# Layer 1's input projection in one pass over its weight blocks instead of two half passes

## The chip, the cores and the metric

One Trainium2 chip; the same program runs on 8 cores, each with one sample of the batch. The metric is the device time of one execution in microseconds on the slowest core.

## The reference

Two layers of a diffusion backbone over 2048 latent tokens and 256 context tokens, model width 1024. Each layer: a token mixer and a gated ConvFFN.

```python
for l in range(DEPTH):                      # DEPTH = 2
    update_ctx = l < DEPTH - 1
    mod = silu(c) @ w_ada[l] + b_ada[l]     # six modulation vectors
    h  = rms_norm(x, g_pre_mix[l]) * (1 + sc1) + sh1
    q, k, v, cv, cgt, sb, scg, su = split(h @ w_in[l])
    a  = latent_window_attention(rope(q), rope(k), v, kc, vc, sink)   # band of 128, context keys, sink
    cf = silu(layer_norm(dwconv31(cv * sigmoid(cgt))))
    s  = sb * dwconv3(scg * su)
    y  = concat(rms_norm(a), rms_norm(cf), rms_norm(s)) @ w_out[l]
    x  = x + gt1 * rms_norm(y)
    h  = rms_norm(x, g_pre_ffn[l]) * (1 + sc2) + sh2
    gate, val = split(dwconv3(h @ w_up[l]))
    x  = x + gt2 * rms_norm((silu(gate) * val) @ w_down[l])
```

In layer 0 the context tokens go through all of it too; in layer 1 they only give keys and values.

## The kernel before, in words

Each core holds the normalised tokens of its sample transposed in SBUF (`HT`, 128 x 8 x 2304, bf16), as 18 tiles of 128 tokens in five groups: 0 to 3 are the latent tokens, 512 each, 4 is the context (256). Everything else shares one large buffer `BIG`, from which views are cut (`WIN` two weight buffers, `KT`, `QT`, `VT`, `UC`, `PP`, `WUP`, `WDN`, `GT` and so on); all of them read `BIG` in the profile. All products go to eight PSUM banks `psf0` to `psf7`.

**The input projection** (`proj`, L368). The weights of `w_in` come in eight blocks of 256 columns (`BLOCKS`, L30): two for the Conformer branch (`conf`), one `sb`, two `short`, one `kv`, two `qk`. A **job** is 8 matmuls of 128 x 512 (or 256 for the context) into one bank, for 128 columns of a block and one token group. After it ACT and DVE drain the bank: a gate and a product (`sig`/`su`, `uc`/`pp`), a plain copy (`sbs`, `v_copy`), or for q and k the rotary embedding (`rope`, L401): an ACT copy `qkb`, a DVE product `rotm0`, one matmul with the permutation (`rot`, operand `PERM` in the profile) into the same bank, a second DVE product `rotm1` that empties the bank, and an addition on GpSimd (POOL, `roped`). The projection is made in two halves of the tokens: half 0 goes over the eight blocks for groups 4, 0 and 1 with banks 0 to 4 in turn and scratch in `TMP`; half 1 goes over them again for groups 2 and 3 with banks 2 and 3 and scratch in `XN`. Each half loads all eight blocks (`win_loads`, L357, into two buffers in turn; a buffer is free when its last job is done).

**The mixer.** Between the halves `program` (L775) starts four more chains of work (`mixer`): `scores`/`values` (attention), `conf` (the 31-tap convolution as 31 matmuls with diagonal weights, `conv`, L546), `short` and `tail` (group norms `gnorm`, output projection `wo`, residual, norm and transposes of the FFN input). They go by tiles T = 0 to 3 of 512 tokens. An attention group (T, c) is five score steps S0 to S4 (each two heads), ten `exp` on ACT, five `pv` steps on PE, then `lden` (Ln, with `ESC`), `rden` and `za`. No score may be placed before the gate of half 1 of the second Conformer block is done (`("gated", l)`, L432), which keeps ACT's tables apart.

**Order.** Which instruction stands where on which engine is fixed at build time by `stage_order`: each chain is a generator that yields the engine and the events that its next step wants, and `weave` always places the step that by the planner's own costs could start first, with small offsets (`RANK`). On the chip each engine takes its steps in that order and waits on semaphores. DMAs of `win`, `wup`, `wdn`, `wout` and `wada` are issued by POOL in its order, those of token tiles by SP.

**Around the change.** The last products of layer 0 (`down`, half 1) run over the tiles 16, 17, 12 to 15, 9 to 11 (and 8 is loaded again), and each finished tile is normed (`norm`: `sq` on ACT, `ms` on DVE, `rstd` on POOL, `xn` on DVE) and, by groups, transposed by PE (operands `IDENT`, `XN`) and scaled into `HT` by ACT (`ht`), through banks 6 and 7 in turn. So token group 2 (tiles 8 to 11) is the last one ready when layer 1's projection begins. After the mixer the FFN goes over 22 weight pairs in two halves (`up`, three jobs of about 385 columns for gate and value each; three buffers `WUP`), then `down`. `wdn_loads` (L725) loads the 5.6 MB of `w_down` in two parts once `wo` of the last tile is done, after the product `gt` of pairs 2 and 5; `wup` of pair p waits until pair p - 3 is done.

## Time and profile before

| | us |
|---|---|
| median of 3 runs | 1993.66 |
| runs | 1989.08, 1993.66, 2023.97 |
| profiled execution, its own time | 1987.34 |
| its span on the slowest core (1) | 1985.8 |
| spans of the cores | 1964.2 to 1985.8 |
| busy: PE, DVE, ACT, POOL | 1792.3, 1116.1, 985.1, 613.0 |

The profile follows one execution on the core that took longest. Times count from its first instruction. "Idle before <- X" is the time that an engine stood idle before an instruction, and what released it. PEclk, the granted clock of PE, is 1.00 at 2.4 GHz. Nearly all matmuls share the helper line L985, so they are told apart by operands and place.

### The profile page before, as it was taken

The numbers are of one execution on the slowest core, as the hardware profiler recorded it, in microseconds if no ns is written. First come the engines' busy times: TensorE is split into PE (matmuls) and PEld (weight loads), VectorE is DVE, ScalarE is ACT, GpSimd is POOL, SyncE is SP. The second block draws the span as 40 slices with busy tenths as digits, with TensorE's granted clock in tenths as the row PEclk, the third lists the DMA queues.
The fourth block names the chain that finished last, engine by engine and source line by source line (L and its number), as shares of the span: only waits on it lengthen the run. The fifth ranks groups of instructions, "written<-read, shape, count | busy, mean of one in ns | idle before, by whom it ended". The sixth has DMA issues, their size and how long they took to land.

```text
span 1985.8 us, 34587 instructions; the slowest of 8 cores (1964.2 to 1985.8 us)
## 1 busy us (share of the span) xinstructions
PE 1792.3 (90%) x11290; PEld 919.0 (46%) x11290; DVE 1116.1 (56%) x2208; ACT 985.1 (50%) x1785; POOL 613.0 (31%) x598
## 2 busy tenths in 40 slices
PE   1688998998878999999999899999989899999997
PEld 1344443445444554455544444444445455445543
DVE  2215156657775972399932433565558688148841
ACT  2523367778653552455532422678766455125521
POOL 1213023233442333333333221232125233333422
PEclk9699999999998999999999999999979899999998
DMA  9696316456568423243322533221126842336511
GB/s 178 145 165 151 54 31 141 102 133 139 131 127 161 71 47 114 84 87 65 64 65 96 138 64 54 45 91 59 54 86 159 160 69 51 106 113 99 85 54 75
DMA packets 49231, 194.14 MB, mean 98 GB/s; under 512 B 6304, under 2 KB 6688, under 8 KB 47008
## 3 DMA queue, kind: packets, MB, share of 16 engines
q0 software_dynamic: 25056, 106.05, 31.8%
q1 hardware_dynamic: 24000, 85.87, 12.3%
q8 instruction: 96, 1.57, 0.3%
q14 instruction: 79, 0.65, 0.1%
HBM read 262.25 MB, written 35.68 MB: 150 GB/s over the span
## 4 chain that ended last, share of the span: by engine, by line
PE 75%; DMA 9%; ACT 5%; issue 5%; DVE 4%; POOL 1%; POOLq 0%; DVEq 0%; ACTq 0%; SPq 0%
PE psf L985 74%; DMA BIG<-wup 4%; DMA BIG<-wada 4%; ACT BIG L1156 3%; DVE BIG L1312 2%; ACT HT L1156 2%; DMA BIG<-win 1%; PE psf L1003 1%; ACT TMP L1156 1%; POOL STAT L1521 1%; DVE XN L1308 0%; DVE TMP L1312 0%; DVE BIG L1304 0%; POOL BIG L1610 0%; DVE TMP L1304 0%
## 5 line engine op out<-in xcount | busy, mean ns | idle before, releaser
L985 PE MATMUL psf<-HT,BIG 128*128 128x386 bf16 (+5 forms) x4960 | 914.1, 345 | 37.5 <-DMA BIG<-wup 25.4
L985 PE MATMUL psf<-BIG 128*128 128x512 bf16 (+7 forms) x3590 | 711.9, 364 | 51.1 <-ACT BIG L1156 26.4
L985 PEld LDWEIGHTS psf<-HT,BIG 128*128 128x128 bf16 x4960 | 487.3, 99 | 444.6 <-issue 71.1
L1312 DVE SCALAR_TENSOR_TENSOR BIG<-psf,VEC,BIG 128x448 f32<-128x448 f32 (+5 forms) x968 | 582.9, 626 | 98.5 <-ACT BIG L1156 62.3
L985 PEld LDWEIGHTS psf<-BIG 128*128 128x128 bf16 (+2 forms) x3590 | 301.2, 99 | 439.0 <-issue 140.7
L1156 ACT ACTIVATE BIG<-psf,VEC 128x384 f32<-128x384 f32 (+2 forms) x484 | 283.1, 587 | 306.3 <-PE psf L985 304.3
L1156 ACT ACTIVATE TMP<-psf 128x512 f32<-128x512 f32 (+1 forms) x156 | 92.3, 591 | 350.2 <-PE psf L985 345.9
L1610 POOL TENSOR_TENSOR BIG<-BIG 128x1152 bf16<-128x1152 bf16 (+1 forms) x88 | 197.0, 2239 | 153.2 <-DVE BIG L1312 153.0
L1156 ACT ACTIVATE BIG<-psf 128x512 bf16<-128x512 f32 (+2 forms) x362 | 196.7, 586 | 83.5 <-PE psf L985 81.4
L1521 POOL TENSOR_TENSOR STAT<-STAT,NHALF 128x1 f32<-128x1 f32 x138 | 87.5, 635 | 486.3 <-DVE STAT L1309 485.5
L1586 POOL TENSOR_TENSOR XT<-XT,TMP 128x512 f32<-128x512 f32 x136 | 173.8, 1298 | 66.6 <-DVE TMP L1312 65.4
L1304 DVE TENSOR_TENSOR STAT<-STAT 128x1 f32<-128x1 f32 x68 | 11.9, 175 | 229.3 <-ACT TMP L1156 229.3
L1597 POOL DMA_DIRECT2D BIG<-wup x88 | 51.7, 588 | 268.6 <-PE psf L985 255.0
L1156 ACT ACTIVATE BIG<-BIG 128x1152 bf16<-128x1152 bf16 (+3 forms) x124 | 119.8, 966 | 7.6 <-DVE BIG L1312 5.6
L1312 DVE SCALAR_TENSOR_TENSOR TMP<-psf,STAT,GB 128x512 f32<-128x512 f32 x136 | 95.8, 746 | 36.9 <-POOL STAT L1521 36.4
L1156 ACT ACTIVATE HT<-psf,AB 128x512 bf16<-128x512 bf16 (+1 forms) x116 | 81.9, 741 | 48.1 <-DVE AB L1325 31.8
L1003 PE MATMUL psf<-IDENT,XN 128*128 128x128 bf16 x560 | 57.2, 238 | 39.2 <-ACT HT L1156 23.3
L1156 ACT ACTIVATE XN<-XT 128x1024 bf16<-128x1024 f32 x70 | 73.6, 1052 | 19.2 <-POOL XT L1586 8.6
L1309 DVE TENSOR_SCALAR STAT<-STAT 128x1 f32<-128x1 f32 x138 | 20.9, 152 | 95.4 <-ACT XN L1156 88.7
L985 PE MATMUL psf<-BIG,ONESB 128*64 128x512 bf16 (+3 forms) x496 | 72.5, 317 | 0.0
L1308 DVE TENSOR_SCALAR XN<-XT,STAT 128x1024 bf16<-128x1024 f32 x70 | 57.4, 822 | 23.9 <-POOL STAT L1521 23.3
L985 PE MATMUL psf<-CCB,BIG 128*128 128x2 bf16 x768 | 25.8, 164 | 47.9 <-DMA BIG<-wada 47.2
(79 smaller groups left out, 972.0 us busy)
## 6 DMA issues: line engine op xcount, KB each, us to landing
BIG<-wup POOLq DMA_DIRECT2D x88, 512.0 KB, 5.9
xs_scratch<-XT SPq DMA_DIRECT2D x52, 512.0 KB, 2.7
XT<-xs_scratch SPq DMA_DIRECT2D x51, 512.0 KB, 3.5
BIG<-wada POOLq DMA_DIRECT2D x40, 512.0 KB, 7.2
XT<-x SPq DMA_DIRECT2D x32, 512.0 KB, 5.5
BIG<-win POOLq DMA_DIRECT2D x32, 512.0 KB, 6.1
BIG<-wdn POOLq DMA_DIRECT2D x4, 2816.0 KB, 25.9
out<-XT SPq DMA_DIRECT2D x16, 512.0 KB, 2.7
```

Source lines behind the costliest of these rows:

```text
L985: return pe.matmul(out, lhsT, rhs, start=start, stop=stop, skip_group_check=True)
L1003: i = pe.transpose(psb[f][:, t * 128:(t + 1) * 128], XN[:, t, k * 128:(k + 1) * 128], IDENT[:])
L1156: return act.activation(out=out, in_=in_, func=func, **kw)
L1304: return dve.tensor_tensor(out=out, in0=in0, in1=in1, op=op)
L1308: return dve.tensor_scalar(out=out, in0=in0, scalar1=s1, scalar2=None, op0=op0)
L1309: return dve.tensor_scalar(out=out, in0=in0, scalar1=s1, scalar2=s2, op0=op0, op1=op1)
L1312: return dve.scalar_tensor_tensor(out=out, in0=in0, scalar=s, in1=in1, op0=op0, op1=op1)
L1521: return pool.tensor_tensor(out=out, in0=in_, in1=NHALF[:, 0:1], op=ALU.pow)
L1586: pool.tensor_tensor(out=x, in0=x, in1=TMP[t1][:, :], op=ALU.add).then_inc(*mark("res", u, hf))
L1597: pool.dma_start(out=WUP[p % 3][:, :, :], in_=wuv).then_inc(*landed("wup%d" % (p % 3), l, half, p))
L1610: pool.tensor_tensor(out=GT[:, p, 0:width], in0=CROW[ub][:, 0:width], in1=CROW[ub + 1][:, 0:width], op=ALU.mult).then_inc(*mark("gt", l, h ...
```

## The change

For layer 1 the projection is one pass: `proj(1, 0)` goes over token groups 4, 0, 1, 2, 3 for each block, with the banks and scratch of half 0, and `proj(1, 1)` is not called; its end is set to that of the first. `win_loads(1)` loads each block once. The mark `gated` is now set where group 3 of the second Conformer block comes in the one pass. Since `mixer(l)` is spawned after `proj(l, 0)`, in layer 1 attention, convolutions and the rest now start after the whole projection. Layer 0 is as before.

```diff
--- before.py
+++ after.py
@@ -355,7 +355,7 @@
             spawn(transposes(gid, GROUPS[g], us, 0, banks))
 
     def win_loads(l):
-        for half in range(2):
+        for half in range(1 if l else 2):
             for bi in range(len(BLOCKS)):
                 buf = bi % 2
                 src = BLOCKS[bi][2] // 2
@@ -368,7 +368,7 @@
     def proj(l, half):
 
 
-        groups = [4, 0, 1] if half == 0 else [2, 3]
+        groups = ([4, 0, 1] if half == 0 else [2, 3]) if l == 0 else [4, 0, 1, 2, 3]
         banks = (0, 1, 2, 3, 4) if half == 0 else (2, 3)
 
         def bank():
@@ -429,7 +429,7 @@
         def gate(kind, it, t1, key1, out):
             yield "ACT", [("pj", it["n"]), hold(*key1)]
             step("sig" if kind == "conf" else "su", ("ACT", act(it["N"]), ("gate", it["n"])), t1=t1, t1_free=take(*key1, *out), **it)
-            if kind == "conf" and half == 1 and it["bi"] == 1 and it["g"] == 3:
+            if kind == "conf" and it["bi"] == 1 and it["g"] == 3:
                 done[("gated", l)] = done[("gate", it["n"])]
 
         def value(kind, it, t1, gn, idx, out):
@@ -794,7 +794,10 @@
             if l + 1 < DEPTH:
                 spawn(vectors(l + 1))
                 spawn(sinks(l + 1))
-            yield from proj(l, 1)
+            if l == 0:
+                yield from proj(l, 1)
+            else:
+                done[("proj", l, 1)] = done[("proj", l, 0)]
             if l + 1 == DEPTH:
                 done[("ada", l)] = now["PE"]
                 spawn(wup_loads(l))
```

What that does to PE's order at the beginning of layer 1's projection (the operand pair `HT,BIG` is a job, `IDENT,XN` a transpose; the 32 transposes ahead are token group 3's, the next ones group 2's). Before:

```order
L1003 MATMUL psf<-IDENT,XN 128x128 x32
L985 MATMUL psf<-HT,BIG 128x512 x64
L1003 MATMUL psf<-IDENT,XN 128x128 x20
L985 MATMUL psf<-HT,BIG 128x512 x96
L985 MATMUL psf<-HT,BIG 128x256 x8
```

After:

```order
L1006 MATMUL psf<-IDENT,XN 128x128 x32
L988 MATMUL psf<-HT,BIG 128x512 x32
L1006 MATMUL psf<-IDENT,XN 128x128 x32
L988 MATMUL psf<-HT,BIG 128x512 x288
L988 MATMUL psf<-HT,BIG 128x256 x8
```

The first eight jobs, blocks 0 and 1 for groups 0 and 1, stood ahead of group 2's transposes, and five of the eight transposes were followed by twelve jobs. Now four jobs stand ahead of them, and all eight stand together.

PE around the end of the projection and the first score (`BIG` alone with 128x512 x2 is a score step of two matmuls, x31 a convolution; `BIG,HT` 128x128 a v job; `PERM` a rotation). Before:

```order
L985 MATMUL psf<-HT,BIG 128x512 x168
L985 MATMUL psf<-TMPB,PERM 128x512 x2
L985 MATMUL psf<-XN,PERM 128x512
L985 MATMUL psf<-BIG 128x512 x2
L985 MATMUL psf<-BIG,HT 128x128 x32
L985 MATMUL psf<-BIG 128x512 x31
L985 MATMUL psf<-BIG 64x512 x2
L985 MATMUL psf<-BIG,ONESB 64x512 x2
L985 MATMUL psf<-BIG 128x512 x2
L985 MATMUL psf<-XN,PERM 128x512
L985 MATMUL psf<-BIG 128x512 x31
L985 MATMUL psf<-BIG,HT 128x128 x32
```

After:

```order
L988 MATMUL psf<-TMPB,PERM 128x512 x2
L988 MATMUL psf<-HT,BIG 128x512 x16
L988 MATMUL psf<-TMPB,PERM 128x512 x2
L988 MATMUL psf<-HT,BIG 128x512 x16
L988 MATMUL psf<-TMPB,PERM 128x512 x2
L988 MATMUL psf<-HT,BIG 128x512 x8
L988 MATMUL psf<-TMPB,PERM 128x512 x2
L988 MATMUL psf<-BIG 128x512 x4
L988 MATMUL psf<-TMPB,PERM 128x512
L988 MATMUL psf<-BIG 64x512 x2
L988 MATMUL psf<-BIG,ONESB 64x512 x2
L988 MATMUL psf<-BIG 128x384 x2
```

Before, the first score came ahead of ten jobs (two v jobs, then q and k), which stand between the scores of T = 0, and its first value product behind a v job and a convolution. Now all jobs and all but two rotations are done, pairs of rotations stand between pairs of jobs, and the first value products follow after two scores and a rotation.

PE around the last attention group (`TMP,ONESB` and `TMPB,ONESB` are sums of the group norms, `HT,BIG` with 385 or 386 columns `up` jobs, `BIG` 128x512 x16 two `wo`). Before:

```order
L985 MATMUL psf<-BIG 64x256 x2
L985 MATMUL psf<-BIG,ONESB 64x256 x2
L1003 MATMUL psf<-IDENT,XN 128x128 x16
L985 MATMUL psf<-TMPB,ONESB 128x512 x2
L1003 MATMUL psf<-IDENT,XN 128x128 x4
L985 MATMUL psf<-HT,BIG 128x385 x8
L985 MATMUL psf<-HT,BIG 128x386 x8
L985 MATMUL psf<-TMP,ONESB 128x512 x4
L1003 MATMUL psf<-IDENT,XN 128x128 x12
L985 MATMUL psf<-HT,BIG 128x386 x8
L985 MATMUL psf<-HT,BIG 128x385 x8
L985 MATMUL psf<-BIG 128x512 x16
```

After:

```order
L988 MATMUL psf<-BIG 64x256 x2
L988 MATMUL psf<-BIG,ONESB 64x256 x2
L988 MATMUL psf<-BIG 128x512 x16
L988 MATMUL psf<-HT,BIG 128x385 x8
L988 MATMUL psf<-HT,BIG 128x386 x8
L988 MATMUL psf<-TMP,ONESB 128x512 x4
L1006 MATMUL psf<-IDENT,XN 128x128 x8
L988 MATMUL psf<-TMPB,ONESB 128x512 x2
L1006 MATMUL psf<-IDENT,XN 128x128 x24
L988 MATMUL psf<-HT,BIG 128x386 x8
L988 MATMUL psf<-BIG 128x512 x16
```

The transposes of T = 2 stood right behind the last value product, since `wo` of T = 2 was made before. Now the last `wo` of T = 2 is the last thing of attention, two `up` jobs and four sums follow, and then the transposes that need its result. The two convolutions of T = 3 also moved, from the last group of T = 2 to the third of T = 3; those of T = 1 from the last group of T = 0 to the second of T = 1. On POOL the sequence at the first `wdn` load is `gt` of pair 2, `wdn`, the `wup` of pair 6 in both; after the change a half of a residual addition stands ahead of that `gt` and another between `wdn` and `wup`. At the projection's start POOL's `win` load of block 2 stood ahead of the rsqrt (`rstd`) of group 2's last tile and now stands behind it.

## Rows read from the trace of the kernel before

**Rows 1.** The page: its first line and engine PE of part 1.

```profile
span 1985.8 us, 34587 instructions; the slowest of 8 cores (1964.2 to 1985.8 us)
...
PE 1792.3 (90%) x11290; PEld 919.0 (46%) x11290; DVE 1116.1 (56%) x2208; ACT 985.1 (50%) x1785; POOL 613.0 (31%) x598
```

**Rows 2.** Stretches of layer 1: length, busy us (x instructions) of each engine, clock, DMA, GB/s.

```profile
1293.00:1303.20 10.20, 8.49 (x72) 3.76 (x70) 5.86 (x12) 8.38 (x17) 0.00 (x0) 0.83 0.25 53
1303.20:1353.20 50.00, 47.40 (x354) 22.55 (x352) 27.83 (x51) 37.28 (x76) 16.52 (x16) 1.00 0.23 86
...
1455.60:1467.30 11.70, 8.66 (x62) 4.10 (x60) 5.22 (x10) 8.72 (x18) 4.58 (x5) 0.63 0.35 118
```

**Rows 3.** Waits of PE from 1107.5 to 1516.4: us in total, times, longest.

```profile
PE psf L985 <- ACT BIG L1156: 14.0, 20, 1.7
```

**Rows 4.** Timeline of PE, 1101 to 1135: start, us, instruction, count [idle before].

```profile
1101.72 0.61 PE L1003 MATMUL psf<-IDENT,XN 128*128 128x128 bf16 x8
...
1107.34 10.95 PE L985 MATMUL psf<-HT,BIG 128*128 128x512 bf16 x43
...
1122.66 0.61 PE L1003 MATMUL psf<-IDENT,XN 128*128 128x128 bf16 x8
...
1125.70 7.07 PE L985 MATMUL psf<-HT,BIG 128*128 128x512 bf16 x32
1134.83 18.53 PE L985 MATMUL psf<-HT,BIG 128*128 128x512 bf16 x88 [2.07 <-DMA BIG<-win]
```

**Rows 5.** Timeline of DVE, 1116 to 1118.

```profile
1116.09 0.69 DVE L1304 TENSOR_TENSOR BIG<-psf,TMP 128x512 bf16<-128x512 f32 x1 [1.14 <-PE psf L985]
...
1117.86 0.75 DVE L1308 TENSOR_SCALAR XN<-XT,STAT 128x1024 bf16<-128x1024 f32 x1 [0.97 <-POOL STAT L1521]
```

**Rows 6.** Timeline of PE, 1172 to 1218: rotations (PERM), jobs (HT) and scores.

```profile
1172.98 0.59 PE L985 MATMUL psf<-TMPB,PERM 128*128 128x512 bf16 x2
1174.31 3.61 PE L985 MATMUL psf<-HT,BIG 128*128 128x512 bf16 x16 [0.73 <-DVE TMP L1304]
...
1179.08 36.54 PE L985 MATMUL psf<-HT,BIG 128*128 128x512 bf16 x168 [0.73 <-DVE TMP L1304]
...
1217.38 0.39 PE L985 MATMUL psf<-BIG 64*128 64x512 bf16 x2 [1.11 <-DVE TMP L1304]
```

**Rows 7.** Timeline of ACT: the Ln that closes each attention group of layer 1.

```profile
1248.12 0.69 ACT L1156 ACTIVATE BIG<-psf,ESC 128x512 f32<-128x512 f32 x1
...
1293.05 0.69 ACT L1156 ACTIVATE BIG<-psf,ESC 128x512 f32<-128x512 f32 x1
1303.23 0.72 ACT L1156 ACTIVATE BIG<-psf,ESC 128x512 f32<-128x512 f32 x1
1317.81 0.70 ACT L1156 ACTIVATE BIG<-psf,ESC 128x512 f32<-128x512 f32 x1
1338.51 0.69 ACT L1156 ACTIVATE BIG<-psf,ESC 128x512 f32<-128x512 f32 x1
...
1455.60 0.70 ACT L1156 ACTIVATE BIG<-psf,ESC 128x512 f32<-128x512 f32 x1
1466.56 0.69 ACT L1156 ACTIVATE BIG<-psf,ESC 128x512 f32<-128x512 f32 x1 [0.79 <-PE psf L985]
```

**Rows 8.** Timeline of PE around the end of layer 1's mixer.

```profile
1450.35 4.22 PE L985 MATMUL psf<-BIG 128*128 128x512 bf16 x20
...
1466.39 1.03 PE L1003 MATMUL psf<-IDENT,XN 128*128 128x128 bf16 x8
...
1482.99 3.62 PE L985 MATMUL psf<-BIG 128*128 128x512 bf16 x16
...
1552.97 57.30 PE L985 MATMUL psf<-HT,BIG 128*128 128x385 bf16 x333 [9.04 <-DMA BIG<-wup]
```

**Rows 9.** Timeline of GpSimd: the first half of `wdn`, the next `wup`.

```profile
1521.54 0.72 POOL L1602 DMA_DIRECT2D BIG<-wdn  x1
1528.20 0.54 POOL L1597 DMA_DIRECT2D BIG<-wup  x1 [5.94 <-DVE BIG L1312]
```

## The prediction

> **What bounds the kernel now.** I read the page first: TensorE (PE) is busy 1792.3 of 1985.8 us, 90% [rows 1]. So only two things can move the time: PE's matmuls (their number doesn't change) and the gaps between them. The profiled execution took 1987.34 us in all, 1.5 us around its span; the three runs have a median of 1993.66. With the run at 2023.97 left out, the other three (1987.34, 1989.08, 1993.66) average 1990.0, and I add the sum to that.
>
> Then the timeline of PE and the stretches of the second layer. Layer 1's projection begins at 1107.34 [rows 4], its first score of attention stands at 1217.38 [rows 6], its last attention group ends at 1466.56 [rows 7], the first `wo` of the last tile group at 1482.99, and from 1552.97, after a 9.04 us wait for a weight block, PE runs almost without a gap to the end [rows 8]. What the change costs or gives is what it does to that last moment. An "attention group" is one head pair c of one tile T: five scores, ten exponentials on ScalarE (ACT), five value products, then one Ln with ESC. Sixteen of these Ln's are layer 1's clock hands [rows 7].
>
> The clock hands show the point of the case. From 1293.05 to 1303.23, a group with nothing large between its scores (I call it bare), took 10.2 us. The next two had 32 matmuls of `wo` (14.6 us) and 32 of `wo` with a conv of 31 (20.7 us) [rows 7]. At 0.216 us a matmul (36.54/168 with the last one's tail [rows 6]) that is 7.7 and 7.1 us for the group itself. So a bare group costs about 3 us more than a filled one. PE there waits for exponentials: 14.0 us in 20 waits over the layer [rows 3], and the granted clock is 0.83 in the bare stretch against 1.00 in the filled one [rows 2].
>
> **The change, part by part.**
>
> *Jobs moved forward.* Ten projection jobs (8 matmuls of 512 columns, 36.54/21 = 1.74 us each [rows 6]) that stood between the scores of tile T = 0 now run ahead of the first score: +17.4 us until the first score. With them go 7 rotations of 0.22 us: +1.5.
>
> *The start.* Block 0 now needs group 2 after four jobs. The fourth job ended at about 1116.0 (VectorE (DVE) takes its bank at 1116.09), and the normalised row that the transposes of group 2 need is ready at 1117.86 + 0.75 = 1118.6 [rows 5]. PE waits 2.6; a weight load no longer stands ahead of that row's rsqrt on GpSimd, so I take 2.4. Then eight transposes with nothing between: those of group 3 took 1101.72 to 1107.34 [rows 4], 5.6 us, and with the last ACT copy 6.4. Before, PE spent 1122.66 to 1125.70 on five of them and about 1.6 on the other three, 4.7: +1.7. After group 3's burst the first four jobs took 8.7 us instead of 4 x 1.74 = 7.0, so such a thin stretch costs 1.7 more; I count it again after the new one. The wait of 2.07 for a `win` block [rows 4] goes, since a block now lasts 14 us of PE instead of 7. Sum: 2.4 + 1.7 + 1.7 - 2.1 = +3.7; between 0 (the row ready in time, no slow clock) and +7.
>
> *Rotation pairs.* After each pair of rotations the next job takes the bank that DVE is still reading: 0.73 us, three times before (one at 1174.31 [rows 6]; the first pair was covered by transposes). By the order of the banks it is eight times now: 5 x 0.73 = +3.7. ACT's, DVE's and GpSimd's part of the pattern keeps up, as the pairs 4.8 us apart before show. Bounds 0 (bank free in time) and +6.
>
> *First attention group.* From the first score to its Ln it took 1248.12 - 1217.38 = 30.7, five jobs among it (8.7) and a rotation more than now (0.2). Without them the first exponentials have less to hide behind, and the load of their table stands bare too; PE's nearest row is the 1.11 us wait there [rows 6]. I take +1.5 (0 to 3). Net -7.4. First score at +26.3, first Ln at +18.9.
>
> *The other 15 groups.* They took 1466.56 - 1248.12 = 218.4 us. The order has changed what stands in them. Now: six bare (T0 c1 to c3, T1 c0, T2 c3, T3 c1) at 10.2 = 61.2; two with eight transposes (T2 c0, T3 c0) at 11.5 = 23.0; T1 c1 with both convs 20.7; T1 c2 with `wo` 14.6; T1 c3 with `wo` and both convs 27.6; T2 c1, c2 with `wo` 29.2; T3 c2 with both convs and half a `wo` 24.2; T3 c3 with `wo` 14.6. Sum 215.1: -3.3. So of the 8.7 us of jobs that left these groups only 3.3 come back; the rest is gap. A bare group is bounded by 7.2 (as if filled) and by 10.96, the last one (1455.60 to 1466.56 [rows 7], clock 0.63 [rows 2]): six of them, -18 to +5.
>
> *The tail.* Before, the last `wo` of T = 2 ended at about 1454.6 and its transposes began at 1466.39, 11.8 us later, under attention [rows 8]. Now that `wo` is the last thing of all, and before the transposes PE has only two `up` jobs and four small matmuls. From the last group to the first `wo` of T = 3: 3.5 (`wo`) + 11.8 + 6.4 (transposes as above) + 1.3 (`up`) = 23.0, and one `up` job fewer is done by then, +1.3, against 1482.99 - 1466.56 = 16.4: +7.9. Bounds 0 and +11.
>
> *The `wdn` load.* Its issue stands at 1521.54 [rows 9], about 5.2 after the last job of pair 2, and PE resumes 31.4 later, at 1552.97 [rows 8]. Since the wait of 9.04 is what PE sees of it, work moved behind the issue is hidden and only the issue's own lateness counts. Now GpSimd does another residual half ahead of it: +1.4 (0 to 3). The eight `win` loads less (6.1 us each) hide behind PE either way: nothing.
>
> Sum: 26.3 - 7.4 - 3.3 + 7.9 + 1.4 = +24.9 us, 1990.0 + 24.9 = 2014.9, 1.3% slower. About 2% either way is what a measurement of this kernel can tell from no change.
>
> Of the clock: the rows show it below full where PE's longest single wait is 1.7 us [rows 2, 3], so a thin stretch is enough. The Trainium skill ("TensorE: Matmul & The Clock Gate", Part 1) lets it fall to 1.2 GHz only after a whole stretch of idleness, which would leave these groups at full clock; the trace does not agree. By the row the sum is +24.9, by the rule +14.7, as worked out in the third rival.
>
> **The rivals.**
> 1. *Exponentials come back in time: not slower.* With the copies, products and sums of eight rope jobs gone from ACT, DVE and GpSimd, an exponential might be ready before PE asks. Then the eight groups counted bare or thin cost 7.2 instead of 10.2 to 11.5: -18.0 - 8.6 = -26.6, and the total is -1.7: 1988. It decides at 7.4 us a bare group. Against it: bare groups before had no rope work beside them either (1293 to 1303) and still took 10.2.
> 2. *PE stays at 1.2 GHz through the bare groups: slower by more than 2%.* Four stand in a row now (T0 c1 to T1 c0), where before one was followed by work. A filled group holds about 5.7 us of matmuls at full clock; at half that is 11.4, with the 1.4 us of waits 12.8. Eight groups: 6 x 2.6 + 2 x 1.3 = +18.2, total +43: 2033. It decides from 12.3 us a group. For it: clock 0.63 in the last group [rows 2]. Against: full load brings the clock back within the group in every such row, and that group still took only 10.96.
> 3. *Clock full in the bare groups.* Of 10.2 us at 0.83, 1.7 is clock; six groups give -10.2, total +14.7: 2005. The rule of the Trainium skill named above leads here. Against it: [rows 2].
> 4. *The tail is hidden.* If the chain behind the last `wo` runs faster on the emptier ACT, or the `wdn` load is issued no later, 7.9 + 1.4 go: +15.6, 2006.
>
> That the change doesn't do what it says is excluded for the projection itself: the order shows one run of 288 matmuls in which all four groups of latent tokens share a weight block.
>
> **How the numbers follow.** The forecast 0.64 (own range 2006 to 2024), rival 1 0.07, rival 2 0.09, rival 3 0.08, rival 4 0.12. The range leaves out rival 1, half of rival 2 and a little of the forecast's tails: 1997 to 2034. Only rival 2 lies beyond 2% slower (0.09); none lies beyond 2% faster, and I leave 0.01 for what I haven't seen.
>
> **What would show it.** First score 26 us later than 1217.38 and its Ln 19 us later; eight waits of 0.73 between rotations and jobs; six Ln distances near 10.2, three of them behind each other right after the first; a wait of PE of 2 to 3 us before group 2's transposes, and one of 7 to 9 before those of T = 2; the last wait for `wup` ending at about 1578. If the bare distances are near 7, or the Ln's are all only as late as before, the sum is wrong at its largest term.

## The result and the profile after

The one-pass kernel takes 2034.39 us (median of 4 runs, 2031.58 to 2037.15) against 1991.51 of the kernel before. The ratio is 1.0219, with a 95% interval of 1.0195 to 1.0244: 43 us slower, not the 25 that were forecast, and just outside the range of 1997 to 2034. Line numbers of the kernel after are 3 higher than before.

The page, its first line and engine PE of part 1:

```profile
span 2031.9 us, 34438 instructions; the slowest of 8 cores (2018.1 to 2031.9 us)
...
PE 1795.8 (88%) x11170; PEld 924.0 (45%) x11290; DVE 1112.3 (55%) x2208; ACT 985.9 (49%) x1785; POOL 603.9 (30%) x590
```

Against [rows 1] PE is busy for 3.5 us more and the span is 46 longer, but the two counts can't be held against each other: this trace of core 6 lacks the records of 120 matmuls (x11170, with all 11290 weight loads). Core 1 has all of them in both traces. From the start of layer 1's projection to the end of its span (length, busy us of each engine, clock, DMA share, GB/s), before and after:

```profile
1107.34:1985.80 878.46, 820.42 (x4790) 406.10 (x4788) 505.79 (x943) 427.45 (x775) 273.08 (x249) 0.97 0.38 88
```

```profile
1100.00:2018.10 918.10, 833.33 (x4791) 408.60 (x4788) 501.95 (x943) 428.44 (x775) 264.71 (x241) 0.96 0.34 79
```

PE's matmuls are the same in number. Of the 39.6 us that core 1 loses here, PE stands idle for 26.7, and for 12.9 it is busy longer with the same matmuls, at a lower granted clock. In the mean over the six cores of either kernel that have all records, it is 26 us of idle time and 17 of slower matmuls. So the loss is no added work: some three fifths of it are idle time, the rest is clock.

To place it I read the same five moments on all eight cores and count from the start of layer 1's projection, since that moment alone differs by up to 16 us from core to core. Means over the cores, in us:

| stretch of layer 1 | before | after | forecast | measured |
|---|---|---|---|---|
| projection's start to first score | 110.4 | 140.0 | +26.3 | +29.6 |
| first score to the first group's Ln | 30.7 | 23.5 | -7.4 | -7.2 |
| the other 15 groups | 215.5 | 215.5 | -3.3 | 0.0 |
| last Ln to first `wo` of T = 3 | 15.6 | 27.4 | +7.9 | +11.8 |
| first `wo` of T = 3 to the end | 502.5 | 511.7 | +1.4 | +9.2 |
| sum | 874.7 | 918.1 | +24.9 | +43.4 |

Of the +7.9, 1.3 is for an `up` job that now comes behind the first `wo` of T = 3; where the table cuts, the forecast is +6.6 for the tail and +2.7 for the last row.

The rows below are of core 6, the slowest. In some executions one die shows a lower granted clock throughout (0.88 to 0.89 against 0.96 in the profiled one of `aslim`) and the time is longer: ratios leave these executions out, and the means of `aslim` are over the other die's four cores.

The start. Timeline of PE from the projection's first matmul; it answers to [rows 4]:

```profile
1115.51 2.77 PE L988 MATMUL psf<-HT,BIG 128*128 128x512 bf16 x6
1118.47 5.56 PE L988 MATMUL psf<-HT,BIG 128*128 128x512 bf16 x25 [0.20 <-issue]
1127.84 0.61 PE L1006 MATMUL psf<-IDENT,XN 128*128 128x128 bf16 x8 [3.81 <-DVE XN L1311]
...
1135.11 5.08 PE L988 MATMUL psf<-HT,BIG 128*128 128x512 bf16 x14 [1.40 <-ACT HT L1159]
```

The four jobs end at 1124.0 and PE waits 3.8 us for the normalised row of group 2, where I had taken 2.4. The wait of 2.07 for a `win` block [rows 4] is gone, as forecast.

The end of the projection. PE again; it answers to [rows 6]:

```profile
1208.94 3.73 PE L988 MATMUL psf<-BIG,HT 128*128 128x128 bf16 x64 [0.73 <-DVE TMP L1307]
...
1251.23 1.89 PE L988 MATMUL psf<-HT,BIG 128*128 128x512 bf16 x8 [0.73 <-DVE TMP L1307]
1253.50 0.38 PE L988 MATMUL psf<-TMPB,PERM 128*128 128x512 bf16 x1 [0.39 <-DVE TMP L1307]
1254.73 0.38 PE L988 MATMUL psf<-TMPB,PERM 128*128 128x512 bf16 x1 [0.84 <-ACT TMPB L1159]
1256.05 0.39 PE L988 MATMUL psf<-BIG 64*128 64x512 bf16 x2 [0.94 <-DVE TMP L1307]
1258.56 0.61 PE L988 MATMUL psf<-BIG 64*128 64x512 bf16 x2 [2.12 <-ACT BIG L1159]
```

There are eight gaps of 0.73, as read from the order. What I had not seen are the gaps of 0.39, 0.84 and 0.94: once no job is left to stand between them, each of the last rotations and the first score wait for a copy or a product, 2.2 us where [rows 6] have one gap of 1.11.

The groups. ACT's Ln's, which answer to [rows 7]:

```profile
1279.42 0.68 ACT L1159 ACTIVATE BIG<-psf,ESC 128x512 f32<-128x512 f32 x1
1290.56 0.69 ACT L1159 ACTIVATE BIG<-psf,ESC 128x512 f32<-128x512 f32 x1
1298.85 0.71 ACT L1159 ACTIVATE BIG<-psf,ESC 128x512 f32<-128x512 f32 x1
1308.36 0.70 ACT L1159 ACTIVATE BIG<-psf,ESC 128x512 f32<-128x512 f32 x1
1321.20 0.75 ACT L1159 ACTIVATE BIG<-psf,ESC 128x512 f32<-128x512 f32 x1
1341.97 0.69 ACT L1159 ACTIVATE BIG<-psf,ESC 128x512 f32<-128x512 f32 x1
...
1494.58 0.67 ACT L1159 ACTIVATE BIG<-psf,ESC 128x512 f32<-128x512 f32 x1
```

Four bare groups behind each other: 11.1, 8.3, 9.5 and 12.8 us, a mean of 10.4; then a group with both convs, 20.8. Four stretches of layer 1 as windows (length, busy us of each engine, clock, DMA share, GB/s), which answer to [rows 2]: the bare groups, the filled one, and the ten us around the end of a wait for `wup`.

```profile
1279.40:1319.80 40.40, 30.14 (x235) 13.04 (x236) 18.62 (x34) 32.45 (x64) 0.00 (x0) 0.83 0.00 1
1319.80:1340.60 20.80, 20.08 (x129) 9.00 (x130) 7.54 (x13) 9.74 (x19) 0.00 (x0) 1.00 0.01 1
...
1585.00:1595.00 10.00, 0.16 (x1) 0.02 (x1) 2.11 (x4) 1.03 (x2) 3.49 (x3) 0.72 0.93 218
1595.00:1605.00 10.00, 9.99 (x47) 5.33 (x48) 5.05 (x9) 3.17 (x6) 0.00 (x0) 0.76 1.07 224
```

The clock is 0.83 in the bare groups, the same as before [rows 2], and 1.00 in the filled group behind them.

The end of the mixer and the first `up` jobs. PE, which answers to [rows 8]:

```profile
1497.13 5.09 PE L988 MATMUL psf<-BIG 128*128 128x512 bf16 x15 [3.05 <-DVE TMP L1315]
1502.05 2.80 PE L988 MATMUL psf<-HT,BIG 128*128 128x385 bf16 x16
1510.23 1.86 PE L988 MATMUL psf<-TMP,ONESB 128*128 128x512 bf16 x4 [5.38 <-DVE TMP L1307]
1511.89 0.64 PE L1006 MATMUL psf<-IDENT,XN 128*128 128x128 bf16 x4
...
1519.35 2.73 PE L988 MATMUL psf<-HT,BIG 128*128 128x386 bf16 x8 [0.80 <-DVE HT L1312]
1522.31 4.55 PE L988 MATMUL psf<-BIG 128*128 128x512 bf16 x15 [0.22 <-issue]
...
1595.01 26.21 PE L988 MATMUL psf<-HT,BIG 128*128 128x385 bf16 x144 [9.85 <-DMA BIG<-wup]
1624.25 5.96 PE L988 MATMUL psf<-HT,BIG 128*128 128x385 bf16 x27 [3.04 <-DMA BIG<-wup]
```

And GpSimd's DMA issues there, which answer to [rows 9]:

```profile
1565.28 0.62 POOL L1605 DMA_DIRECT2D BIG<-wdn  x1
...
1567.84 0.58 POOL L1600 DMA_DIRECT2D BIG<-wup  x1 [0.64 <-PE psf L988]
...
1589.99 0.59 POOL L1605 DMA_DIRECT2D BIG<-wdn  x1
...
1605.92 0.53 POOL L1600 DMA_DIRECT2D BIG<-wup  x1 [15.34 <-PE psf L988]
```

PE waits for `wup` twice now: 9.85 behind the first half of `wdn`, 3.04 behind the second (14.5 us together in the mean over cores, 7.8 and 6.6, against 9.1). The forecast had one wait.

### The profile page after: what moved, and what is told of

The parts are those of the page before. It is cut to its first block, busy times and chain, and to the rows that moved or that the text cites. A ratio compares the mean times of both kernels' runs of the same rounds, so it can differ in the third digit from the quotient of the medians.

```text
span 2031.9 us, 34438 instructions; the slowest of 8 cores (2018.1 to 2031.9 us)
## 1 busy us (share of the span) xinstructions
PE 1795.8 (88%) x11170; PEld 924.0 (45%) x11290; DVE 1112.3 (55%) x2208; ACT 985.9 (49%) x1785; POOL 603.9 (30%) x590
## 4 chain that ended last, share of the span: by engine, by line
PE 73%; DMA 10%; ACT 6%; issue 6%; DVE 4%; POOL 1%; POOLq 0%; ACTq 0%; DVEq 0%; another core or an unknown queue 0%; SPq 0%
PE psf L988 72%; DMA BIG<-wada 5%; DMA BIG<-wup 5%; ACT BIG L1159 3%; DVE BIG L1315 2%; ACT HT L1159 2%; PE psf L1006 1%; ACT TMP L1159 1%; DVE TMP L1307 0%; DVE TMP L1315 0%; POOL STAT L1524 0%; ACT XN L1159 0%; DVE XN L1311 0%; DVE BIG L1307 0%; DMA XT<-xs_scratch 0%
## 5 line engine op out<-in xcount | busy, mean ns | idle before, releaser
L988 PE MATMUL psf<-HT,BIG 128*128 128x386 bf16 (+5 forms) x4931 | 911.2, 346 | 40.2 <-DMA BIG<-wup 26.3
L988 PE MATMUL psf<-BIG 128*128 128x512 bf16 (+9 forms) x3522 | 711.1, 367 | 71.0 <-ACT BIG L1159 34.1
L1159 ACT ACTIVATE TMP<-psf 128x512 f32<-128x512 f32 (+1 forms) x164 | 96.9, 591 | 383.5 <-PE psf L988 379.8
L1307 DVE TENSOR_TENSOR STAT<-STAT 128x1 f32<-128x1 f32 x68 | 12.9, 190 | 230.2 <-ACT TMP L1159 230.1
L1311 DVE TENSOR_SCALAR XN<-XT,STAT 128x1024 bf16<-128x1024 f32 x70 | 55.2, 792 | 24.9 <-POOL STAT L1524 24.4
## 6 DMA issues: line engine op xcount, KB each, us to landing
BIG<-wdn POOLq DMA_DIRECT2D x4, 2816.0 KB, 27.2
```

The source lines that it names most:

```text
L988: return pe.matmul(out, lhsT, rhs, start=start, stop=stop, skip_group_check=True)
L1159: return act.activation(out=out, in_=in_, func=func, **kw)
L1307: return dve.tensor_tensor(out=out, in0=in0, in1=in1, op=op)
L1311: return dve.tensor_scalar(out=out, in0=in0, scalar1=s1, scalar2=None, op0=op0)
```

## The experiments

Each is an edit of the one-pass kernel, except two of the kernel before. Numbers after "+" are means over the cores, counted from the projection's start, as in the table.

**`g2last`: group 2 later in a block.**

```diff
-        groups = (...) if l == 0 else [4, 0, 1, 2, 3]
+        groups = (...) if l == 0 else [4, 0, 1, 3, 2]
...
-            if kind == "conf" and it["bi"] == 1 and it["g"] == 3:
+            if kind == "conf" and it["bi"] == 1 and it["g"] == (3 if l == 0 else 2):
```

> The one-pass kernel with the sequence groups of a layer-1 block in the order 4, 0, 1, 3, 2, so that group 2's transposes stand behind six projection jobs instead of four. Nothing else of TensorE's order is changed. Theory A (the start was sized too small: TensorE waits 3.8 us for XN, since four jobs at 2 us don't cover the making of group 2's rows): the wait goes to 0 to 0.5, the first score comes 3 to 4 us sooner after the projection's start than in the one-pass kernel (136 instead of 140 in the mean over cores), and the end follows by as much: 2030 to 2031, ratio to the kernel before 1.020. Theory B (the start is given back by another wait: the wait for a weight block that was gone in the one-pass kernel returns with 2 us behind block 0): the first score 1 to 2 us sooner, the end the same within 2 us. Theory C (the jobs in front of the score are bound by nothing but the amount of work, so a wait there only moves): nothing changes, ratio 1.022.

The first score comes at +136.4 instead of +140.0, the end at +913.7 instead of +918.1, and no stretch between differs by more than 0.5 us from the one-pass kernel's. The ratio is 1.0212 (1.0190 to 1.0235), which can't be told from 1.0219, so this rests on the traces. PE of core 6 now has six jobs ahead of group 2's transposes and no wait in front of them:

```profile
1099.09 12.11 PE L988 MATMUL psf<-HT,BIG 128*128 128x512 bf16 x48
1111.04 0.61 PE L1006 MATMUL psf<-IDENT,XN 128*128 128x128 bf16 x8
```

Theory A: the start is 3.6 us of the loss.

**`conf1`: the tail's work moved into the groups.**

```diff
-        spawn(conf(l, nT), RANK["conf"])
+        spawn(conf(l, nT), RANK["conf"] if l == 0 else -1.0)
```

> The one-pass kernel with one rank changed in layer 1: the chain of the long convolutions comes ahead of the other chains, as a result of which the output projections of the second token block (T=2) are done before the last attention group, and group T=2's transposes stand right behind that group as in the kernel before. The work is the same. Theory A (a tail of work that no longer fits into the groups costs 11.7 us, 27.3 us against 15.6 between the last group's logarithm and the first output projection of T=3): that distance falls to 15 to 18 us, the groups themselves take 215 to 219 us, and the time is 8 to 12 us under the one-pass kernel's, ratio to the kernel before 1.016 to 1.018. Theory B (what is moved into the groups makes them longer by its own time, because they hold 83% TensorE work already): the groups take 223 to 227 us and the time stays within 2 us of the one-pass kernel's, ratio 1.022. Theory C (the early convolutions leave the later groups bare): slower than the one-pass kernel by 3 us or more.

The tail falls from 27.4 to 14.3 us, and the groups grow from 215.5 to 226.4, the first one by 3.2 besides. End at +919.5 against +918.1, ratio 1.0235 (1.0219 to 1.0251). Theory B: with the ranks that the planner has, the 12 us of the tail are not a place where time is lost, only the place where it shows. Moved into the groups they cost the same.

**`wdnlate`: the second half of `wdn` three column pairs later.**

```diff
-            yield "POOL", [..., ("gt", l, 0, 2 + 3 * h)]
+            yield "POOL", [..., ("gt", l, 0, 2 + (3 if l == 0 else 6) * h)]
```

> The one-pass kernel with one trigger changed in layer 1: the second half of the down-projection weight is asked for behind the product of column pair 8 of the first up-projection half instead of pair 5. TensorE's, VectorE's and ScalarE's orders are unchanged. Theory A (the second wait of 3 to 5 us for an up-projection tile comes from the two big transfers following each other 24.7 us apart, which leaves no time for the prefetch to recover; the kernel before had 27.2): the second wait falls under 1 us, the first stays at 9 to 10, and the time falls by 4 to 5 us, ratio to the kernel before 1.0195. Theory B (each big transfer costs what it costs, wherever it stands): the second wait moves by three column pairs and the time stays within 1.5 us, ratio 1.022.

Between the two. The second wait is found 20 us later, at +530 in place of +510, and is half as long in the mean over cores (3.3 us from 6.6, 0.8 to 5.4 by core), while the first grows from 7.8 to 9.4: 12.7 us for both, from 14.5. The end is at +914.8, 3.3 us sooner. The ratio, 1.0209 (1.0190 to 1.0227), can't be told from 1.0219. So a later trigger carries half of the wait along.

**`hybrid`: one pass for five blocks, two for the last three.**

```diff
-        for half in range(1 if l else 2):
-            for bi in range(len(BLOCKS)):
-                buf = bi % 2
+        for half in range(2):
+            for bi in range(5 if half and l else 0, len(BLOCKS)):
+                buf = (bi + l * half) % 2
...
+        first = [4, 0, 1] if half == 0 else [2, 3]
...
+            if l and half and bi < 5:
+                continue
+            groups = [4, 0, 1, 2, 3] if l and bi < 5 else first
...
-            if l == 0:
-                yield from proj(l, 1)
-            else:
-                done[("proj", l, 1)] = done[("proj", l, 0)]
+            yield from proj(l, 1)
```

> The one-pass kernel for the first five weight blocks of layer 1; its last three blocks (key and value, query, query) are made in two passes as before, with attention started between them, so that the ten jobs of 2 us that these blocks have for groups 2 and 3 stand beside the first attention groups again, in half 1's banks. The weight loads are 11 instead of 8 (16 in the kernel before). Theory A (the loss is the cover: ten jobs with their 17 us and seven rotations that stood in the gaps of the attention groups now stand in front of them, and what follows in the tail): the first score comes 19 to 22 us sooner than in the one-pass kernel (118 to 121 against 140 after the projection's start), the distances between the groups and the tail return to those of the kernel before, and the time is 1995 to 2000, ratio 1.002 to 1.004, with the 3 to 6 us left being the start with its wait before group 2's transposes. Theory B (the loss comes from the merging of the first blocks too, by the clock of a bare stretch or by the banks' order, and not from the ten jobs alone): the ratio stays at 1.010 or over. Theory C (attention started early doesn't matter, TensorE's total work sets the time): ratio 1.018 to 1.022.

First score at +118.5, first group 29.7, tail 15.8, last stretch 502.6 (502.5 before), end at +885.4: 32.7 of the 43.4 us are back with the ten jobs at their old place. What stays is +10.7, of which 8.1 is ahead of the first score (a wait of 2.6 for group 2's row and five gaps of rotations among it) and 3.2 in the other fifteen groups (218.7; 226.3 on one core, 216.4 to 219.5 on the others). Its profiled run took 1998.75 us; the other three took 2003.22, 2052.67 and 2280.26, too far apart for a ratio. Theory A in mechanism, with a remainder twice as large as I gave it.

**`ghost10`: the planner's order without the ten jobs.** The planner keeps an estimate of each engine's time and orders by it. Here it is told of ten jobs for which nothing is issued.

```diff
+    def filler(l):
+        for i, (c, ki) in enumerate(((0, 1), (0, 1), (0, 2), (0, 3), (0, 4), (1, 1), (1, 2), (1, 4), (2, 2), (2, 4))):
+            f = 2 + i % 2
+            yield "PE", [("pv", l, 0, c, ki), hold("ps", f)]
+            step("fill", ("PE", pe(4096), ("fill", i)), i=i)
...
                 done[("proj", l, 1)] = done[("proj", l, 0)]
+                spawn(filler(l), -0.5)
```

> The one-pass kernel; the planner alone is told of ten jobs of one projection's length beside attention groups 0 to 2 of layer 1, and nothing is issued for them. So the same instructions as in the one-pass kernel run in the order that the kernel before has behind its first groups: the last output projections of T=2 stand inside the groups and its transposes and gated sums behind the last one. Theory A (TensorE's work that needs cover has none in either order): 27.4 us of tail become about 16, the fifteen other groups become longer by as much, the time is within 3 us of the one-pass kernel's, ratio to the kernel before 1.020 to 1.023. Theory B (a part of the loss is the planner's order in the groups and the tail, which it made for a program without the ten jobs: 266.4 us from first score to first output projection of T=3 with 19 us less work than the 261.8 of the kernel before): the stretch falls to 255 to 260, the time by 6 to 11 us, ratio 1.016 to 1.019.

Between the theories in the groups and beyond B in time: 2018.80 us, ratio 1.0133 (1.0097 to 1.0168), end at +904.8. The same instructions in another order are 13.3 us faster. The tail is 15.1 instead of 27.4, the first group 3.2 and the other fifteen 5.4 longer: 262.7 from first score to first `wo` of T = 3 against 266.4. The larger part, 9.6, is behind that: 502.1 instead of 511.7. There is one wait for `wup` again, but for 0.86 us on one core: 9.3 us in the mean, 5.2 less than in the one-pass kernel. GpSimd's issues and PE in this kernel (core 6):

```profile
1542.91 0.72 POOL L1612 DMA_DIRECT2D BIG<-wdn  x1
1549.57 0.54 POOL L1607 DMA_DIRECT2D BIG<-wup  x1 [5.94 <-DVE BIG L1322]
...
1570.14 0.60 POOL L1612 DMA_DIRECT2D BIG<-wdn  x1
...
1574.16 11.09 PE L995 MATMUL psf<-HT,BIG 128*128 128x385 bf16 x52 [8.86 <-DMA BIG<-wup]
```

**`fill10`: ten real jobs in these places.** The order is that of `ghost10` on every engine, with the ten jobs put in.

```diff
+            def fill(i, f, f_free):
+                free(f_free)
...
+                for k in range(8):
+                    j = mm(psf[f][:, 0:512], IDENT[:], DIAG[:, 4 * k:4 * k + 4, :].rearrange("p a b -> p (a b)"), k == 0, k == 7)
+                j.then_inc(*mark("fill", i))
```

> The same order as in the experiment with the planner's ten unissued jobs, and now ten jobs of eight matmuls of 128x512 each are issued at these places, in the banks of half 1, on operands that are in memory (the identity and the convolution's diagonals); nobody reads what they make. TensorE has 17 us more work than in the one-pass kernel. Theory A (the ten jobs of the kernel before ran in time that the attention groups leave idle, and moving them ahead of the first score has paid for them a second time): the time stays within 4 us of that of the same kernel without them, and the stretch from first score to first output projection of T=3 is within 4 us of it too. Theory B (the groups are full, so that ten jobs cost there what they cost anywhere, and the loss of the one-pass kernel has another cause): 12 to 17 us more than without them, ratio to the kernel before 1.027 or more.

PE's largest wait on core 6 in the stretch 1240 to 1480 (us in total, times, longest), and the windows from the first score to the first Ln and over the next three groups, two of them thin and the third with both convolutions (length, busy us of each engine, clock, DMA share, GB/s):

```profile
PE psf L995 <- ACT BIG L1174: 15.2, 18, 2.1
```

```profile
1240.26:1271.74 31.48, 28.85 (x155) 12.20 (x156) 14.00 (x21) 9.19 (x15) 5.00 (x5) 0.90 0.25 47
1271.74:1319.09 47.35, 44.15 (x292) 18.57 (x290) 16.75 (x29) 28.39 (x53) 0.00 (x0) 1.00 0.16 34
```

The same in `ghost10`, where nothing stands in these places:

```profile
PE psf L995 <- ACT BIG L1166: 21.8, 22, 2.4
```

```profile
1241.54:1268.14 26.60, 22.52 (x126) 9.29 (x126) 11.17 (x16) 9.09 (x16) 5.02 (x5) 0.88 0.18 36
1268.14:1319.40 51.26, 39.86 (x241) 16.06 (x240) 19.39 (x33) 28.35 (x55) 0.00 (x0) 0.77 0.22 42
```

Four of the ten jobs stand in the first of the two windows and lengthen it by 4.9 us. Six stand in the second, and it is 3.9 us shorter with them: the clock is 1.00 instead of 0.77, and PE waits less for exponentials. The end is at +907.0 against +904.8 of `ghost10`: 17.4 us of TensorE work for 2.2, as in theory A. In time the two are further apart than theory A allows: 2030.62 us, ratio 1.0199 with 1.0144 to 1.0254, against 1.0133 with 1.0097 to 1.0168. The intervals overlap. Over the three executions of each that the ratio counts, the spans in the mean over cores are 2013.6 and 2008.6 us. So the price of 2.2 rests on one traced execution of each; 5.0 by these spans is still far from 17.4.

**`aslim`, `bslim`: eight of the ten jobs cut to an eighth.** The eight query jobs of groups 2 and 3 in layer 1 have one matmul instead of eight, so seven of eight slices of their inner product are left out; once in the kernel after, once in the kernel before.

```diff
-                for k in range(8):
-                    i = mm(..., k == 0, k == 7)
+                cut = l == 1 and bi >= 6 and g in (2, 3)
+                for k in range(7 if cut else 0, 8):
+                    i = mm(..., cut or k == 0, k == 7)
```

> The one-pass kernel with the eight query jobs of layer 1 that have sequence groups 2 and 3 cut from eight matmuls to one each (seven of the eight slices of the inner product are left out for them, so TensorE has 56 matmuls of 128x512 less, 12 us by the 1.72 us of a job's eight). In this kernel the jobs stand ahead of the first score. Theory A (ahead of the first score the jobs are on the path): first score 9 to 12 us sooner than in the one-pass kernel, 128 to 131 after the projection's start, and the time 9 to 12 us less, ratio to the kernel before 1.016 to 1.017. Theory B (the rotations on VectorE, ScalarE and GpSimd behind them set the pace there): 0 to 5 us less, ratio 1.019 to 1.022.

> The kernel before with the same eight jobs cut in the same way; here they stand between the scores of the first three attention groups. Theory A (there the attention groups leave idle what the jobs take): the time falls by 0 to 3 us, ratio to the kernel before 0.9985 to 1.000. Theory B (TensorE's work costs the same wherever it stands, and the one-pass kernel's loss has another cause): the time falls by 10 to 12 us, ratio 0.994 to 0.995.

12 us of matmuls less. In the kernel after: first score at +133.7 (139.8 on the same four cores), end at +911.3 (917.4), 6.1 us less, ratio 1.0200 (1.0177 to 1.0222). In the kernel before: end at +872.2 (874.7), 2.5 us less, and nothing in time, ratio 1.0000 (0.9985 to 1.0014). So beside the groups the work is nearly free, as theory A says there. Ahead of the first score the 6.1 us lie between the theories (9 to 12, 0 to 5) and the ratio in theory B's range: the work is on the path, but only for half its length when it gets that short. PE of core 6 then waits longer for the rotations' chain, 12.3 us in 21 waits instead of 8.0 in 11. Its waits from the projection's start to the first score, in `aslim` and in the one-pass kernel:

```profile
PE psf L988 <- DVE TMP L1308: 8.9, 17, 1.9
PE psf L988 <- ACT TMPB L1160: 3.4, 4, 0.9
```

```profile
PE psf L988 <- DVE TMP L1307: 7.2, 10, 0.9
PE psf L988 <- ACT TMPB L1159: 0.8, 1, 0.8
```

**`bwdn8`, `awdn8`: `wdn` in eight pieces, in both layers.**

```diff
-        for h in range(2):
-            yield "POOL", [..., ("gt", l, 0, 2 + 3 * h)]
+        for h in range(8):
+            yield "POOL", [..., ("gt", l, 0, 2 + 2 * h)]
...
-                pool.dma_start(out=WDN[:, 11 * h:11 * h + 11, :], ...).then_inc(*landed("wdn%d" % h, l))
+                k0, k1 = 11 * h // 4, 11 * (h + 1) // 4
+                pool.dma_start(out=WDN[:, k0:k1, :], ...).then_inc(*landed("wdn%d" % (h % 2), l))
```

> The kernel before the change with the down-projection weight loaded in eight pieces instead of two, in both layers, behind the products of column pairs 2, 4, ... 16 of the first up-projection half, so that a tile of the up-projection weight comes between two pieces. Theory A (the waits for up-projection tiles, 9.1 us in layer 1's mean over cores and about as much again in layer 0, are there because one transfer of eleven rows of blocks holds the DMA engines while three tiles of prefetch run out): the waits fall to 0 to 3 us a layer and the time by 10 to 18 us, ratio 0.991 to 0.995. Theory B (the engines move a given number of bytes, and the same load of up and down weights in the first half waits wherever it is cut): the waits are spread and add up to the same, ratio 0.999 to 1.001.

> The one-pass kernel with the same eight pieces. If the 9 us that the one-pass kernel loses between the first output projection of T=3 and the end (511.7 against 502.5) are the second wait behind the down-projection weight and the slower clock after it, then this stretch comes to within 2 us of that of the kernel before with the same pieces, and the difference of the two kernels falls from 43 to 34 to 38 us. If they are something else in the up-projections (their order against group T=3's transposes), the stretch stays 7 to 10 us longer.

The kernel before with this edit takes 1953.17 us, ratio 0.9809 (0.9778 to 0.9839): faster than both kernels, and by twice what I expected. TensorE's and ScalarE's instructions stand in the same order with the pieces as without, in both kernels, so the gain is not a new order. No core waits for `wup` in layer 1 any more. In the profiled executions 31 of the 38 us are to be seen (mean over the cores). From part 6 of its page (KB each, us to landing), where the page of the one-pass kernel, in the second fence, has four loads with a median of 27.2 us:

```profile
BIG<-wup POOLq DMA_DIRECT2D x88, 512.0 KB, 5.4
...
BIG<-wdn POOLq DMA_DIRECT2D x12, 768.0 KB, 7.7
```

```profile
BIG<-wdn POOLq DMA_DIRECT2D x4, 2816.0 KB, 27.2
```

Layer 1's projection starts 16.2 us sooner (layer 0's share) and the last stretch is 487.8 instead of 502.5. In layer 1, 9.1 of these 14.7 us are the waits. On core 6 the stretch is 13.7 shorter, and 10.1 of it lie ahead of the last down-projection (which starts 409.3 instead of 419.4 behind the first `wo` of T = 3), so 2 more than its waits of 8.2; that fits the clock of 0.7 to 0.8 around such a wait, shown above. The rest, some 3.6, comes after the last down-projection has begun and before the span's end, and I can't say from what.

The one-pass kernel with the pieces: 1989 in the profiled run, ratio 1.0025 (0.9976 to 1.0074), last stretch 489.5. Against 487.8 that is +1.7. So all but 2 of the 9.2 us that this kernel loses behind the mixer are the two `wdn` transfers. From the projection's start to the end the two kernels with the pieces are 35.2 us apart (895.5 and 860.3), inside the 34 to 38 expected. Their ratios to the kernel before, 1.0025 and 0.9809, lie 43 us apart, but the first has an interval of 20 us; the fastest executions, 1985.26 and 1952.30, are 33 apart.

**`allfix`: the three edits together** (`g2last`, the ten unissued jobs, the eight pieces).

> The one-pass kernel with the three edits that each took something back: sequence group 2 last in a block, the planner told of ten jobs beside the first groups, and the down-projection weight in eight pieces. By the sum of the parts measured so far, from the projection's start in the mean over cores: first score 136.4, from there to the first output projection of T=3 262.7, from there to the end 487.8, together 887 against 918 of the one-pass kernel and 860 of the kernel before with eight pieces. Theory A (what is left is the work that was moved out of the attention groups, and no later edit takes it back): 885 to 889, some 26 us over the kernel before with eight pieces, time 1976 to 1984. Theory B (the parts overlap, since the edit of the order had already taken the second wait for an up-projection tile): 890 or over.

First score +136.4, 261.7 to the first `wo` of T = 3, 487.0 to the end: +885.1 against +887 by the sum, and 24.8 more than the +860.3 of the kernel before with the same pieces. Time 1981.42, ratio 0.9954 (0.9921 to 0.9988). Theory A: the parts add up, and some 25 us remain that none of them takes back.

## Why the prediction was wrong

It named the right mechanism for its largest term, the jobs moved forward, and mis-sized four terms, all in the same direction; together they are 18.3 of the 18.5 us that it missed.

*Jobs moved forward, +17.4 and +1.5: right.* `fill10` shows that ten such jobs cost 2.2 us beside the groups, and `hybrid` that putting them back returns 32.7 us, of which 21.5 are ahead of the first score. `aslim` qualifies it: the rotations' chain behind the jobs is nearly as long as the jobs, so shorter jobs would give back only half.

*The start, +3.7, and the gaps of the rotations, +3.7: 3.3 too small together.* On core 6 the wait before group 2's transposes is 3.8 and not 2.4; `g2last` takes it away and gains 3.6. The transposes take 7.3 us to the next job and not 6.4. The rest, about 1, is at the last rotations, which have no job between them. I had counted the rotation pairs that are followed by a job and not those that are followed by nothing.

*First attention group, -7.4: right* (-7.2).

*The other 15 groups, -3.3: nothing came back.* The groups themselves came out as forecast: 215.5 against 215.1, the four bare ones in a row 10.4 against 10.2. The sum hides shifts, though: in the mean over cores the bare group T3 c1 took 15.3 and not 10.2, and T3 c2 17.3 and not 24.2. Wrong was what they were held against. The 218.4 of the profiled core is the slowest of eight; their mean is 215.5. A term that compares a count with one core's stretch needs that stretch from all cores.

*The tail, +7.9: 3.9 too small.* I had the last `wo` of T = 2 done 3.5 us behind the last Ln; on core 6 it is done after 7.6, since it waits 3.05 for a product that frees its bank and its matmuls take 5.1. From there to the transposes it is 9.7, less than the 11.8 taken, with the wait of 5.38 before the sums inside it. The transposes take 7.5 instead of 6.4, and the `up` job behind them 3.0 instead of 1.3. That makes 27.7 instead of 23.0. Besides, the 16.4 of the kernel before was again one core's, where the mean is 15.6. `conf1` and `ghost10` show that this work has little free place: 13.1 us of tail moved into the groups lengthen them by 14.1, and 12.3 by 8.6.

*The `wdn` load, +1.4: 7.8 too small, and the largest error.* I followed one transfer and one wait. The second half of `wdn` had a wait of its own already on four of eight cores before (0.4 to 2.5 us), and on every core after. The step that failed reads "work moved behind the issue is hidden and only the issue's own lateness counts": that leaves out the second transfer, asked for 24.7 us later, whose wait of 6.6 us in the mean comes on top, and the slower clock behind each wait. `awdn8` against `bwdn8` leaves +1.7 when the big transfers are gone; `ghost10` loses the second wait by order alone. What makes the second wait grow is not shown: the two issues stand 24.7 us apart here and 27.2 before and in `ghost10`, but in `wdnlate`, with the second one three pairs later still, half of it stays.

*What the forecast had no term for* is that the planner orders by its own estimate of time: with ten jobs less beside the first groups it chose another order for all groups and for the tail. I had read that order and priced it piece by piece, but against itself, not against an order like that of the kernel before; such a one, with the same instructions, is 13.3 us better (`ghost10`). So the 43.4 us are some 13 for the order (9.6 of it behind the mixer, where the `wdn` transfers are), 4 for the start, and 25 to 26 for ten jobs and their rotations taken out of time that was free.

*The rivals.* Rival 1 (exponentials in time) didn't occur: the bare groups took 10.4. Rival 2 gave almost the measured time, 2033, by luck, for a cause that didn't occur: clock 0.83 in four bare groups, not half of full. Rival 3 (clock full there) is refuted by the same row. The Trainium skill ("TensorE: Matmul & The Clock Gate", section "A second HAM failure mode: psum-queue depth-cycling") tells of a kernel whose TensorE pauses briefly between groups of matmuls, and whose clock goes back and forth between its two levels. The row of 0.83 agrees, with no wait over 1.7 us in those groups. Rival 4 (tail hidden) went the other way.

## What to carry to other kernels

Work that fills the gaps of a stage bound by latency is nearly free there and costs its full time elsewhere, so ask of each instruction that a change moves what it covered, not what it reuses: here eight weight loads, which cost about 2 us of waiting, were saved at the price of ten jobs' cover, some 25 us. When an order comes from a planner, try its other orders with the same instructions before blaming the change. And when an engine waits for a small transfer, look for the large one ahead of it in the same queue: cut into pieces and put between the small ones, it gave 38 us in a kernel where the change in question was about 43.

## What the runs showed of the hardware

- In the one-pass kernel a load of 512 KB issued 2.6 us behind one of 2816 KB landed only when that was through (the large one at 1587.9, the small one at 1594.9): PE resumes at 1595.01, 27.2 us after the small one's issue at 1567.84, where the page has 5.7 for small loads. The DMA share was 0.93 to 1.07 in these windows, so the engines were full. The same bytes in eight pieces removed every wait of PE for `wup` in layer 1.
- The wait of 9.85 us cost more than its length: in the ten us after it the granted clock was 0.76, with PE busy for 9.99 of them.
- More work can make a stretch shorter: six jobs of 1.74 us put into three groups, two of them thin, took these from 51.3 to 47.4 us, with the granted clock at 1.00 instead of 0.77. The third group, with 62 matmuls of the convolutions in it, was among those that ran faster.
